# Moving the causal mask and the absolute value of a stick-breaking attention stage from TensorE and ScalarE to VectorE

## The edit

The score product is no longer followed by a product that adds -1e30 to the masked entries of a diagonal block. Softplus is multiplied by a 0/1 matrix `keep` in the first 128 columns of diagonal steps, and the exponent has the matrix `neg` (0 or -1e30) added there, both by VectorE. ScalarE no longer makes |z|; VectorE makes -|z| = min(-z, z) from the evacuated z, two steps ahead of the exponent, and ScalarE's exp takes it without a scale of -1. `keep` is made once at the start. Two semaphores (`spm`, `tm`) order the two-part writes on diagonal steps, and the copies of `ident` and `neg` to fp32r go.

```diff
--- before.py
+++ after.py
@@ -173,6 +173,8 @@
                 dve.wait_ge(made, 5)
                 dve.tensor_scalar(c["neg_new"][:, :], c["keep_new"][:, :], 1.0, -NEG, ALU.subtract,
                                   ALU.mult).then_inc(kept, 1)
+                dve.wait_ge(made, 4)
+                dve.tensor_scalar(c["keep"][:, :], c["neg"][:, :], 1.0 / -NEG, 1.0, ALU.mult, ALU.add).then_inc(kept, 1)
 
 
 def norm_phase(nc, c, A, hT_hi, hT_lo, source, i):
@@ -1602,8 +1604,6 @@
         spl_lo = k.sb("spl_lo", [P, 3, 512], F32R)
         suffix_r = k.sb("suffix_r", [P, P], F32R)
         before_r = k.sb("before_r", [P, P], F32R)
-        ident_r = k.sb("ident_r", [P, P], F32R)
-        neg_r = k.sb("neg_r", [P, P], F32R)
         a = k.sb("a", [P, 3, 512])
         kt = [k.sb(f"kt{n}", [P, HH, HD // Q, P]) for n in range(2)]
         qd = k.sb("qd", [P, 2, HEADS * QP])
@@ -1625,7 +1625,7 @@
         krow = k.ps("krow")
         vout = k.ps("vout")
         s = {n: k.sem(n) for n in (
-            "sph spo tris zero biased qb zr zev nab ee el spr tri tsub ax pvd oev ktr kr rev kdone dzev dnab dee dl dspr "
+            "sph spo tris zero biased qb zr zev nab ee el spm spr tri tm tsub ax pvd oev ktr kr rev kdone dzev dnab dee dl dspr "
             "rs rr dc dt dax vdone ve sel so nz nzev nx ne nln nm nsr nt na nout ys_end gated gsl").split()}
         kl, vl = begun.kl, begun.vl
         hl = [k.sem(f"hl{n}") for n in range(2)]
@@ -1748,18 +1748,13 @@
                     act.wait_ge(s["zr"], t + 1)
                     if t >= 3:
                         act.wait_ge(s["tsub"], t - 2)
-                    if t >= 2:
-                        act.wait_ge(s["spr"], t - 1)
-                    bias_h = c["rowb"][:, 2 * HD + h:2 * HD + h + 1]
-                    act.activation(soft[:, t % 2, 0:n], zbank[t % 2][:, 0:n], ACT.Abs, bias=bias_h, scale=SCALE
-                                   ).then_inc(s["nab"], 1)
-                    act.activation(z[:, t % 3, 0:n], zbank[t % 2][:, 0:n], ACT.Identity, bias=bias_h, scale=SCALE
-                                   ).then_inc(s["zev"], 1)
+                    act.activation(z[:, t % 3, 0:n], zbank[t % 2][:, 0:n], ACT.Identity,
+                                   bias=c["rowb"][:, 2 * HD + h:2 * HD + h + 1], scale=SCALE).then_inc(s["zev"], 1)
 
                 def log_part(t):
                     n = steps[t][4]
                     act.wait_ge(s["nab"], t + 1)
-                    act.activation(soft[:, t % 2, 0:n], soft[:, t % 2, 0:n], ACT.Exp, scale=-1.0).then_inc(s["ee"], 1)
+                    act.activation(soft[:, t % 2, 0:n], soft[:, t % 2, 0:n], ACT.Exp).then_inc(s["ee"], 1)
                     act.wait_ge(s["ee"], t + 1)
                     act.activation(soft[:, t % 2, 0:n], soft[:, t % 2, 0:n], ACT.Ln, bias=1.0).then_inc(s["el"], 1)
 
@@ -1836,15 +1831,27 @@
 
             @block.vector
             def _(dve):
-                def softplus(t):
+                def negated(t):
                     n = steps[t][4]
                     dve.wait_ge(s["zev"], t + 1)
+                    dve.scalar_tensor_tensor(out=soft[:, t % 2, 0:n], in0=z[:, t % 3, 0:n], scalar=-1.0,
+                                             in1=z[:, t % 3, 0:n], op0=ALU.mult, op1=ALU.min).then_inc(s["nab"], 1)
+
+                def diagonals(t):
+                    return sum(x[5] for x in steps[:t])
+
+                def softplus(t):
+                    n, diag = steps[t][4:6]
                     dve.wait_ge(s["el"], t + 1)
                     if t:
                         dve.wait_ge(s["spo"], t)
                     dve.scalar_tensor_tensor(out=spl[:, 0:n], in0=z[:, t % 3, 0:n], scalar=0.0,
                                              in1=soft[:, t % 2, 0:n], op0=ALU.max, op1=ALU.add
-                                             ).then_inc(s["spr"], 1)
+                                             ).then_inc(s["spm" if diag else "spr"], 1)
+                    if diag:
+                        dve.wait_ge(s["spm"], diagonals(t) + 1)
+                        dve.tensor_tensor(spl[:, 0:P], spl[:, 0:P], c["keep"][:, :], ALU.mult
+                                          ).then_inc(s["spr"], 1)
 
                 def low(t):
                     n = steps[t][4]
@@ -1855,13 +1862,17 @@
                                       ALU.subtract).then_inc(s["spo"], 1)
 
                 def exponent(t):
-                    n = steps[t][4]
+                    n, diag = steps[t][4:6]
                     lo = 512 - n
                     dve.wait_ge(s["tri"], t + 1)
                     if t >= 3:
                         dve.wait_ge(s["pvd"], t - 2)
                     dve.tensor_tensor(a[:, t % 3, 0:n], z[:, t % 3, 0:n], cbank[:, lo:512], ALU.subtract
-                                      ).then_inc(s["tsub"], 1)
+                                      ).then_inc(s["tm" if diag else "tsub"], 1)
+                    if diag:
+                        dve.wait_ge(s["tm"], diagonals(t) + 1)
+                        dve.tensor_tensor(a[:, t % 3, 0:P], a[:, t % 3, 0:P], c["neg"][:, :], ALU.add
+                                          ).then_inc(s["tsub"], 1)
 
                 def output(t):
                     h, ch = steps[t][0:2]
@@ -1877,6 +1888,8 @@
                     u, x = t // 2 + 1, t % 2 * 2
                     if t and steps[t - 1][7]:
                         output(t - 1)
+                    if t + 2 < NSTEP:
+                        negated(t + 2)
                     if u < NU:
                         turn(u, x)
                     if t + 1 < NSTEP:
@@ -1963,11 +1976,13 @@
                     cols = slice(i * T_S, (i + 1) * T_S)
                     dve.tensor_tensor(onew[:, :, cols], vout[:, 0:HEADS * T_S].rearrange(
                         "p (h t) -> p h t", h=HEADS), onew[:, :, cols], ALU.add).then_inc(s["so"], 1)
-                for made, source in ((ident_r, "ident"), (neg_r, "neg"), (suffix_r, "suffix"), (before_r, "before")):
-                    dve.tensor_copy(made[:, :], c[source][:, :]).then_inc(s["tris"], 1)
                 for x in range(PG):
                     turn(0, x)
+                negated(0)
+                negated(1)
                 softplus(0)
+                dve.tensor_copy(suffix_r[:, :], c["suffix"][:, :]).then_inc(s["tris"], 1)
+                dve.tensor_copy(before_r[:, :], c["before"][:, :]).then_inc(s["tris"], 1)
                 low(0)
                 for h in range(HEADS):
                     ins = dve.tensor_scalar(bias[:, :, h, :], c["ones"][:, 0:2 * QW].rearrange("p (x y) -> p x y", x=2),
@@ -2002,14 +2017,8 @@
                         pe.wait_ge(s["zev"], t - 1)
                     if first and ch == 0:
                         pe.wait_ge(hl[h % 2] if h else begun.scored, 32 * ((h + 1) // 2) if h else 32)
-                    ins = pe.matmul(zbank[t % 2][:, 0:n], kh[:, h % 2, kb * P:(kb + 1) * P], qh[:, h % 2, q0:q0 + n],
-                                    start=True, stop=not diag, skip_group_check=True)
-                    if diag:
-                        if t == 0:
-                            pe.wait_ge(s["tris"], 2)
-                        ins = pe.matmul(zbank[t % 2][:, 0:P], ident_r[:, :], neg_r[:, :], start=False, stop=True,
-                                        skip_group_check=True)
-                    ins.then_inc(s["zr"], 1)
+                    pe.matmul(zbank[t % 2][:, 0:n], kh[:, h % 2, kb * P:(kb + 1) * P], qh[:, h % 2, q0:q0 + n], start=True,
+                              stop=True).then_inc(s["zr"], 1)
 
                 def values(t):
                     h, ch, kb, q0, n, diag, first, last = steps[t]
@@ -2034,7 +2043,7 @@
                         pe.matmul(cbank[:, 512 - m:512], before_r[:, :], spl_lo[:, (t - 1) % 3, 0:m], start=False,
                                   stop=False, skip_group_check=True)
                     if t == 0:
-                        pe.wait_ge(s["tris"], 4)
+                        pe.wait_ge(s["tris"], 2)
                     pe.wait_ge(s["sph"], t + 1)
                     pe.matmul(cbank[:, 512 - n:512], suffix_r[:, :], spl_hi[:, t % 3, 0:n], start=first, stop=False,
                               skip_group_check=True)
@@ -2157,7 +2166,7 @@
     with ExitStack() as ctx:
         k = Kit(nc, ctx, "c_")
         c = {"ident": k.sb("ident", [P, P]), "ones": k.sb("ones", [P, P]), "suffix": k.sb("suffix", [P, P]),
-             "before": k.sb("before", [P, P]), "neg": k.sb("neg", [P, P]),
+             "before": k.sb("before", [P, P]), "neg": k.sb("neg", [P, P]), "keep": k.sb("keep", [P, P]),
              "keep_new": k.sb("keep_new", [SAMPLES, SAMPLES]), "neg_new": k.sb("neg_new", [SAMPLES, SAMPLES]),
              "short": k.sb("short", [P, GROUPS, 16]), "vec": k.sb("vec", [P, 46]),
              "rowb": k.sb("rowb", [P, 2 * HD + HEADS])}
```

## What the kernel has to compute

```python
def sb_block(q_blk, qpos_blk, k, v, kpos, bias):
    z = jnp.einsum('bqhd,bkhd->bhqk', q_blk, k) * (HEAD_DIM ** -0.5)
    z = z + bias[None, :, None, None]
    mask = kpos[None, :] < qpos_blk[:, None]
    log_beta = jax.nn.log_sigmoid(z)
    log_rem = jnp.where(mask, log_beta - z, 0.0)          # = -softplus(z) inside the mask
    later = lax.cumsum(log_rem, axis=3, reverse=True) - log_rem
    a = jnp.where(mask, jnp.exp(log_beta + later), 0.0)
    return jnp.einsum('bhqk,bkhd->bqhd', a, v)
```

## The kernel as it stood

| | us |
|---|---|
| median of 3 executions | 2747.85 (2743.23 to 2749.44) |
| time of the profiled execution | 2747.85 |
| span of the profile | 2746.1 |
| TensorE busy in the span | 2448.0 (89%) |
| VectorE busy | 989.9 (36%) |
| ScalarE busy | 862.5 (31%) |
| attention stage of the prompt, about | 1805 to 2490 of the span |

### One profiled run, no edit

One profiled execution on the slowest core, in us unless ns is written; L12 is line 12 of the kernel. 1 busy time (PEld: TensorE's weight loads), 2 busy tenths in 40 slices (PEclk: granted clock), 3 DMA queues, 4 the chain that ended last, 5 costly groups with the idle time before them and its releaser, 6 DMA issues. The chain is left out here.

```text
span 2746.1 us, 42572 instructions
## 1 busy us (share of the span) xinstructions
PE 2448.0 (89%) x17253; PEld 2029.3 (74%) x17253; DVE 989.9 (36%) x1469; ACT 862.5 (31%) x1662; POOL 186.0 (7%) x377
## 2 busy tenths in 40 slices
PE   5699999996499779999999989669999999996899
PEld 4599999885478679999999988545555555542687
DVE  5422243103321130122012110357777777753311
ACT  4321111113210141112110011336666666665200
POOL 0000000201000000000001120121011111110000
PEclk9799999988799879999999998878999999998999
DMA  4422210211443332233231122647999999974432
GB/s 169 142 70 80 80 49 10 101 43 58 149 143 92 102 108 93 94 126 115 97 137 58 47 86 78 177 139 263 361 363 373 371 380 369 373 262 143 146 92 71
DMA packets 203708, 426.34 MB, mean 155 GB/s; under 512 B 22965, under 2 KB 116257, under 8 KB 203497
## 3 DMA queue, kind: packets, MB, share of 16 engines
q1 hardware_dynamic: 193209, 387.58, 40.4%
q0 software_dynamic: 10304, 36.05, 3.5%
HBM read 361.75 MB, written 62.37 MB: 154 GB/s over the span
## 5 line engine op out<-in xcount | busy, mean ns | idle before, releaser
L80 PE MATMUL o_bank<-o_w_hi,o_y_hi 128*128 128x512 f32 x576 | 228.7, 397 | 60.6 <-DVE o_w_lo L1247 60.3
L81 PE MATMUL o_bank<-o_w_lo,o_y_hi 128*128 128x512 f32 x576 | 227.3, 395 | 0.0
L82 PE MATMUL o_bank<-o_w_hi,o_y_lo 128*128 128x512 f32 x576 | 226.8, 394 | 0.0
L80 PEld LDWEIGHTS o_bank<-o_w_hi,o_y_hi 128*128 128x128 f32 x576 | 110.0, 191 | 88.4 <-issue 46.5
L1895 DVE STREAM_TRANSPOSE b_kt<-bf_kraw 128x768 f32<-128x768 f32 x172 | 166.4, 968 | 0.0
L1371 ACT ACTIVATE i_stage<-i_bank 128x352 f32<-128x352 f32 x108 | 50.1, 465 | 347.9 <-PE i_bank L82 347.9
L2058 PEld LDWEIGHTS b_krow<-b_kt,b_qd 128*32 128x32 f32 x3072 | 105.3, 111 | 70.0 <-issue 54.8
L80 PE MATMUL i_bank<-h_hT_hi,h_w_hi 128*128 128x352 f32 x432 | 140.7, 326 | 2.1 <-PEq L75 2.1
L2005 PE MATMUL b_zbank<-bf_qh,bf_kh 128*128 128x512 f32 (+3 forms) x288 | 134.2, 549 | 8.5 <-PEq L75 8.5
L80 PE MATMUL i_bank<-h_hT_hi,i_w_hi 128*128 128x352 f32 x432 | 141.1, 327 | 0.0
L2058 PE MATMUL b_krow<-b_kt,b_qd 128*32 128x128 f32 x3072 | 140.9, 280 | 0.0
(11 more groups left out here) (308 smaller groups left out, 5623.5 us busy)
## 6 DMA issues: line engine op xcount, KB each, us to landing
bf_vpage<-in_cache_sb_v_dram SPq DMA_DIRECT2D x128, 768.0 KB, 7.2
bf_kraw<-in_cache_sb_k_dram SPq DMA_DIRECT2D x172, 384.0 KB
l_w<-in_cache_sb_k_dram SPq DMA_DIRECT2D x84, 384.0 KB
o_y<-scratch_yT SPq DMA_DIRECT2D x18, 1024.0 KB, 6.6
o_w<-in_w_out_dram SPq DMA_DIRECT2D x16, 1024.0 KB
l_w<-in_w_in_sb_dram SPq DMA_DIRECT2D x8, 1536.0 KB
i_w<-in_w_in_sb_dram SPq DMA_DIRECT2D x8, 1536.0 KB
l_w<-in_cache_mem_k_dram SPq DMA_DIRECT2D x16, 512.0 KB, 4.2
```

The costliest lines, as they stand in the source:

```text
L80: pe.matmul(out, stat_hi, mov_hi, start=first, stop=False)
L81: pe.matmul(out, stat_hi, mov_lo, start=False, stop=False)
L82: return pe.matmul(out, stat_lo, mov_hi, start=False, stop=last)
```

## Forecast, written ahead of the run

In the attention stage TensorE and DMA engines were nearly full and work ran in fixed order; 22 us more TensorE waiting less about 10 us of mask products made 12 us slower: 2760 us, range 2728 to 2800.

## Measured

| | before | after |
|---|---|---|
| median, us | 2745.73 (4 executions) | 2778.78 (4 executions) |
| lowest to highest | 2743.23 to 2749.44 | 2775.95 to 2779.4 |
| span of the profile | 2746.1 | 2777.2 |
| VectorE busy in the span | 989.9 | 1106.2 |
| ScalarE busy | 862.5 | 799.4 |

A forecast was written before the change was run, and what follows sets the result against it.

The forecast's parts named there:

- VectorE gets 113 to 120 us of work and then stands at about 91 of 100: Attention stage: -|z| and mask passes add 113 to 120 us to VectorE, raising it from about 74 to 91 of 100.
- The small passes were sized at 0.28 us: Two more 128x128 VectorE passes on each of 96 diagonal steps, 0.28 us each from the nearest row, 54 us.
- on a diagonal step the two passes put 0.5 to 0.6 us between softplus and what waits for it: Diagonal steps: two small passes lie between softplus and its high part, and before the exponential, 0.5 to 0.6 us.
- the absolute value taken off ScalarE gives back 0.575 us: Diagonal steps: removing ScalarE's Abs pass returns 0.575 us, set against the 0.5 to 0.6 us of new small passes.
- TensorE so waits 0.15 us more per step, 22 us in 144 steps: Attention stage: VectorE's waits shrink less than its work grows, so TensorE waits 0.15 us more per step, 22 us.
- the removed mask products give back 10 us: TensorE, attention stage: of 96 mask products' 45.6 us, 10 to 20 us was estimated regained; about 10 us was subtracted.
- the -|z| pass stands ahead of the transposes: VectorE's queue: -|z| precedes transposes that once ran during ScalarE's passes, so waits shrink less than work grows; no separate size.
- The named way to the other side: ScalarE loop sets the pace; lost Abs and masks shorten steps until DMA fills, about 2% of 600 us: 2733 us; faster 0.33.

## Looking back

### Why the prediction was right in its direction and wrong in its size

The forecast was 12 us slower; the measured loss is 33 us. The main cause of the loss is the pair of small mask passes that VectorE makes on 96 diagonal steps. Step by step, with ratios to the kernel before:

| kernel | us | ratio | difference to the line above |
|---|---|---|---|
| before | 2742.4 to 2745.7, by the chip | 1 | |
| -abs(z) on VectorE, mask left on TensorE | 2734.8 | 0.9958 | 11 us less |
| two more 128x128 passes on a spare tile, behind the low part | 2753.0 | 1.0037 | 22 us more |
| the two passes on the chain, as the masks | 2781.2 | 1.0132 | 26 us more |
| TensorE's mask products taken off: the changed kernel | 2778.8 | 1.0118 | 4 us less, not told apart from zero |

So about 48 us are the two passes: 22 us at a place behind the low part, on an engine that stood at 83% busy (475 of 570 us) without them, and 26 us more (28 us between the two medians, taken on the same chip) for standing in the chain between softplus and what TensorE waits for. All of the loss lies in the diagonal steps: from one softplus to the next they took 462.2 us in all before and 496.9 us after, and the other steps 224.8 and 224.7 us.

- That VectorE gets 113 to 120 us of work and then stands at about 91 of 100. The size of the work was right: 116.3 us. In the stage VectorE then was busy 489 of 570 us, 86%; it did not fill. The small passes were sized at 0.28 us and took 0.292 us. The Trainium skill, in "VectorE: DVE Perf Modes", section "The TRN2 errata — SBUF-src ops pay a fixed extra latency per instruction", gives (N + 151) / 0.96 ns for a fp32 tensor_tensor of N columns. The estimate from it for N = 128 is 291 ns, more than half of it independent of the width; the trace agrees (292 ns for 128x128). For N = 512 it gives 691 ns, where the low part, right behind another pass, took 0.65 us.
- That on a diagonal step the two passes put 0.5 to 0.6 us between softplus and what waits for it, while the absolute value taken off ScalarE gives back 0.575 us. The first half was right: the time from softplus to the low part went from 1.63 to 2.19 us in the mean of the diagonal steps. The second half is the step that failed. The two were set off against each other, but they lie in different places. The absolute value stood ahead of ScalarE's exp and ln, in front of softplus; taking it off shortens a wait of VectorE (123.9 us before softplus, then 6.3 us there and 53.1 us before -|z|), and by itself it gained 11 us. The mask passes lie behind softplus, in front of the low part that TensorE's sum waits for and of the exponent, and cost 48 us, most of the 96 x 0.56 = 54 us by which they lengthen the chain.
- That TensorE so waits 0.15 us more per step, 22 us in 144 steps. This term was mis-sized by that exchange: 48 - 11 = 37 us took its place, and the loss falls on the 96 diagonal steps. In the profile TensorE's idle time in the stage grew by 26 us (42.5 to 68.5). The rest of the 35 us by which the stage grew is 9 us more of busy time, and TensorE's clock was granted at half for 17 us longer (34.3, then 51.4 us). What it does in 17 us at half it does in 9 us at full, so by this estimate the clock cost 9 us at most. The forecast had no term for this.
- That the removed mask products give back 10 us. With the products put back on TensorE beside the mask passes the kernel took 2781.2 us, ratio 1.0132 (1.0111 to 1.0154) against 1.0118 (1.0104 to 1.0133) without them: about 4 us, and not told apart from nothing, though these products had shown 45.6 us of busy time. This term, too, was too large.
- That the -|z| pass stands ahead of the transposes, so that the waits shrink less than the work grows. For this pass taken by itself the outcome was the other way: with the mask on TensorE, moving the absolute value to VectorE gained 11 us. The place costs something all the same: VectorE waited 53.1 us for z there, and with the pass one place earlier in its queue the kernel took 2767.0 us, some 10 us less, though 61.7 us of waiting came up before softplus.
- The named way to the other side, that ScalarE's passes set the pace, so that both parts together gain and the time is 2733 us. The -|z| pass alone came out there (2734.8 us), but the masks, which were to help, cost 44 us. That the two numbers are so near is luck: the 2733 us were reckoned from how full the DMA engines are.

The Trainium skill, in "Perfetto Trace Analysis", section "Optimizing Scalar/DVE Operations", speaks of engines that "aren't saturated, but are causing bubbles on other engines", and advises breaking up instructions there so that work may be completed sooner. Rows here show this state: VectorE was busy 86%, and TensorE's matmuls waited 63.9 us for it (32.4 for the exponent, 31.5 for the low part) where they had waited 41.7 us (16.5 + 25.2). No run here tries the advice.

What stays open: how much of the 33 us is the granted clock, beyond that it is 9 us at most, and why the two parts together cost 16 us more than their sum (28 us for the masks alone, with the absolute value still on ScalarE, and -11 us for -|z| alone, against 33 us together). So the price of the masks depends on where the absolute value is made: 28 us with it on ScalarE, 44 us with it on VectorE. VectorE's idle time in the stage fell with each part, so the second one finds less to hide in, but no run isolates that.

### What to carry to other kernels

Work moved to an engine with idle time costs by its place in that engine's queue. Before the busy shares are added up, mark which passes stand between a producer and what another engine waits for, and time that stretch in the trace (here 1.63 us, then 2.19 us). Small passes there cost most of their length (48 us for 192 passes of 0.292 us, 56 us in all); behind that point the same passes cost less, 22 us, though on an engine at 83% still not nothing. When a change has two parts, price them apart: here one gained 11 us and the other, on top of it, cost 44 us.

### What the runs showed of the hardware

- A fp32 tensor_tensor pass of 128x128 took 292 ns, one of 128x512 (the low part) about 0.65 us: a quarter of the elements for 45% of the time. Where it had to wait for the pass ahead of it, it also lost the overlap of some 0.08 us that independent passes had.
- 96 mask products that show 45.6 us of busy time on TensorE in the kernel before gave back nothing that the runs can tell from zero (ratio 1.0132 with them, 1.0118 without).
- TensorE's granted clock fell to half in short stretches behind idle time: in the changed kernel, in 6.9 us behind a stretch in which TensorE was busy 4.66 of 6.80 us. With 26 us more idle time in the stage, 17 us more stood at half.
- The same softplus pass took 557 ns in the mean before and 521 ns after. Before, 123.9 us of idle time lay ahead of its passes, after only 6.3 us; of the 72 passes of 512 columns in the changed kernel the 61 that followed directly on another pass took 0.65 us in the mean, the 11 after a wait 0.70 us.
